# The two fullest experts of a mixture of experts, each in one item of up to 208 and 176 rows

## The edit

The two experts with most rows each get an item of their own, of up to 208 and 176 rows, between the fixed first item and the loops; their rows are taken out of the counts and ranks from which the other items are listed. In such a big item the first stage has the weights stationary: w_hi of 128 x 128 with the rows' high and low halves side by side moving (416 or 352 columns), then w_lo with the high half alone (208 or 176). The sums come out with the hidden dimension on the partitions, so there is no transpose; VectorE adds the two halves. In the second stage g is stationary as before, once for the first 128 rows (three passes) and once for the rest: 80 rows in three passes, or 48 rows with high and low halves side by side in 96 in two. The x of a big item is gathered with the tokens stationary and the selection matrix moving. Later items multiply 96 rows of zeros along in the second half of the y product.

```diff
+BIG = (208, 176)
+WIDE = max(BIG)
+FIXED = 1 + len(BIG)
+GROUPS = FE // 256
+BEHIND = 2
+
+
+def second_rows(b):
+    n = BIG[b] - P
+    return 2 * n if n <= SMALL else n
+
+
+def big_slots():
+    slots = []
+    for j in range(GROUPS + BEHIND):
+        if j < GROUPS:
+            slots += [("w1", j), ("w3", j)]
+        if j >= BEHIND:
+            slots.append(("w2", j - BEHIND))
+    return slots
+
+
+BIG_SLOTS = big_slots()
+assert len(BIG_SLOTS) == ES
+Y_BIG_AT = (1, 3)
+BIG_GATE_AT, BIG_NEXT_AT = 10, 13
+TAIL = ES - BEHIND - 1
...
-        x_m = sb("x_m", [P, 2, KC, P], F32R, at=moe)
+        x_all = sb("x_all", [P, KC * 2 * WIDE], F32R, at=moe)
+        x_m = x_all[:, 0:2 * KC * P].rearrange("p (s k n) -> p s k n", s=2, k=KC)
+        x_big = [x_all[:, 0:KC * 2 * w].rearrange("p (k n) -> p k n", k=KC) for w in BIG]
...
             with eng.Fori(0, MAX_SMALL) as d:
                 with eng.If(n_small > d):
-                    small(d + 1, eng.value_load(n_items[0:1, 1:2], min_val=0, max_val=MAX_LARGE) + d + 1)
+                    n_large = eng.value_load(n_items[0:1, 1:2], min_val=0, max_val=MAX_LARGE)
+                    small(d + 1, n_large + d + FIXED, n_large + d + 1)
                 eng.nop()
-            return eng.value_load(n_items[0:1, 3:4], min_val=0, max_val=LIST)
+            return eng.value_load(n_items[0:1, 3:4], min_val=0, max_val=LIST + FIXED)
...
+            def gather(width, chunks, at):
+
+                for k in chunks:
+                    for s, h in enumerate((h_tok_hi, h_tok_lo)):
+                        for i, (t0, tn) in enumerate(TILES):
+                            mm = pe.matmul(at(k)[:, s * width:(s + 1) * width], h[i][0:tn, k * P:(k + 1) * P], sel_m[0:tn, i, 0:width],
+                                           start=(i == 0), stop=(i == 2), skip_group_check=True)
+                return mm
+
+            def gather_big(b, part, first_bank):
+
+                pe.wait_ge(ev("big_sel_ready"), b + 1)
+                if part:
+                    pe.wait_ge(ev("big_x_ready"), 2 * b + 1)
+                mm = gather(BIG[b], range(4 * part, 4 * part + 4), lambda k: banks[:, first_bank + k % 4, :])
+                mm.then_inc(ev("big_x_filled"), 1)
+
+            def gather_large():
+
+                pe.wait_ge(ev("large_sel_ready"), 1)
+                for half in range(2):
+                    mm = gather(P, range(4 * half, 4 * half + 4), lambda k: banks[:, k // 2, k % 2 * 2 * P:(k % 2 + 1) * 2 * P])
+                    mm.then_inc(ev("large_rows_filled"), 1)
+
...
+            def big_unit(b, w, n, between=None):
+
+                kind, j = BIG_SLOTS[n]
+                width = BIG[b]
+                count = GROUPS * b + j
+                pe.wait_ge(ev("moe_lo_ready"), ES * w + n + 1)
+                hi, lo = w_unit(n)
+                if kind == "w2":
+                    pe.wait_ge(ev("big_g_lo_ready"), count + 1)
+                    if j == 0:
+                        pe.wait_ge(ev("moe_y_added"), 4 * w)
+                    g = big_g(b, j)
+
+                    def rows_of_first(t, h):
+                        c = slice(t * D + h * 512, t * D + (h + 1) * 512)
+                        first, first_low = g[:, t, 0:P], g[:, t, 2 * width - P:2 * width]
+                        for i, (x, y) in enumerate(((first, hi), (first, lo), (first_low, hi))):
+                            mm = pe.matmul(banks[:, 4 + h, :], x, y[:, c], start=(j == 0 and t == 0 and i == 0),
+                                           stop=(j == GROUPS - 1 and t == 1 and i == 2), skip_group_check=True)
+                        return mm
+
+                    def rows_of_second(t, h):
+                        c = slice(t * D + h * 512, t * D + (h + 1) * 512)
+                        rows = second_rows(b)
+                        if rows > width - P:
+                            passes = ((g[:, t, P:P + rows], hi), (g[:, t, P:P + rows], lo))
+                        else:
+                            second, second_low = g[:, t, P:width], g[:, t, width:width + rows]
+                            passes = ((second, hi), (second, lo), (second_low, hi))
+                        for i, (x, y) in enumerate(passes):
+                            mm = pe.matmul(banks[0:rows, 6 + h, :], x, y[:, c], start=(j == 0 and t == 0 and i == 0),
+                                           stop=(j == GROUPS - 1 and t == 1 and i == len(passes) - 1), skip_group_check=True)
+                        return mm
+
+                    for t in range(2):
+                        for h in range(2):
+                            mm = rows_of_second(t, h)
+                    if j == GROUPS - 1:
+                        mm.then_inc(ev("big_second_filled"), 1)
+                    for t in range(2):
+                        if t == 1 and between is not None:
+                            between()
+                        for h in range(2):
+                            mm = rows_of_first(t, h)
+                else:
+                    at = 0 if kind == "w1" else 2
+                    if j:
+                        pe.wait_ge(ev("big_h1_kept" if kind == "w1" else "big_h3_kept"), count)
+                    hi, lo = (x.rearrange("p (k n) -> p k n", k=KC) for x in (hi, lo))
+                    for m in range(2):
+                        c = slice(m * P, (m + 1) * P)
+                        for k in range(KC):
+                            pe.matmul(banks[:, at + m, 0:2 * width], hi[:, k, c], x_big[b][:, k, :],
+                                      start=(k == 0), stop=False, skip_group_check=True)
+                            mm = pe.matmul(banks[:, at + m, 0:width], lo[:, k, c], x_big[b][:, k, 0:width],
+                                           start=False, stop=(k == KC - 1), skip_group_check=True)
+                mm.then_inc(ev("moe_units_used"), 1)
+
+            def big_gate_rows(b, w):
+                rows = second_rows(b)
+                pe.wait_ge(ev("moe_gsel_ready"), w + 1)
+                for i, (t0, tn) in enumerate(TILES):
+                    pe.transpose(banks[:, 0, t0:t0 + tn], gsel_t[0:tn, i, :], ident[0:tn, 0:tn])
+                for i, (t0, tn) in enumerate(TILES):
+                    mm = pe.transpose(banks[0:rows, 1, t0:t0 + tn], gsel_second[0:tn, i, 0:rows], ident[0:tn, 0:tn])
+                mm.then_inc(ev("moe_gs_filled"), 1)
+
+            def big(b, w):
+                last = b == len(BIG) - 1
+                for n in range(ES):
+                    if n == 0:
+                        pe.wait_ge(ev("big_x_ready"), 2 * b + 2)
+                        if b == 0:
+                            pe.wait_ge(ev("small_x_ready"), 2)
+                        else:
+                            pe.wait_ge(ev("moe_gs_kept"), w)
+                    if n == ES - 1 and not last:
+
+                        def between():
+                            pe.wait_ge(ev("big_x_ready"), 2 * b + 4)
+                            big_gate_rows(b, w)
+
+                        big_unit(b, w, n, between)
+                    else:
+                        big_unit(b, w, n)
+                    if n in Y_BIG_AT:
+                        y_part(w - 1, Y_BIG_AT.index(n), second_rows(b - 1) if b else 0, b)
+                    if n == TAIL:
+                        pe.wait_ge(ev("big_h1_kept"), GROUPS * (b + 1))
+                        pe.wait_ge(ev("big_h3_kept"), GROUPS * (b + 1))
+                        if last:
+                            gather_large()
+                        else:
+                            gather_big(b + 1, 0, 0)
+                    if n == TAIL + 1:
+                        if last:
+                            pe.wait_ge(ev("large_x_ready"), 2)
+                            big_gate_rows(b, w)
+                        else:
+                            gather_big(b + 1, 1, 0)
 
             rows_small(0)
             cols_small(0)
 
-            last = items(pe, lambda: small(0, 0, first=True), small, large)
-            y_part(last, 0)
-            y_part(last, 1)
+            def fixed():
+                small(0, 0, 0, first=True)
+                for b in range(len(BIG)):
+                    big(b, b + 1)
+
...
+            def big(b, w):
+                last = b == len(BIG) - 1
+                width = BIG[b]
+                summed, lit, _linear, product = big_parts(b)
+                for n in range(ES):
+                    if b == 0 or n >= WBUF:
+                        cast(w, n)
+                    if n == WBUF - 1:
+                        keep_out(w - 1)
+                    kind, j = BIG_SLOTS[n - WBUF] if n >= WBUF else ("", 0)
+                    if kind == "w1":
+                        act.wait_ge(ev("big_h1_kept"), GROUPS * b + j + 1)
+                        act.activation(lit, summed, ACT.Silu).then_inc(ev("big_silu_ready"), 1)
+                    if kind == "w3":
+                        act.wait_ge(ev("big_g_ready"), GROUPS * b + j + 1)
```

(148 more changed lines are left out.)

187 lines of the change are left out of this document (114 added, 73 removed).

## The computation

```python
def _moe(h, w_router, b_router, w1, w3, w2):
    logits = (h @ w_router + b_router).astype(jnp.float32)
    top_l, top_e = lax.top_k(logits, MOE_TOPK)          # 2 of 8
    gates = jax.nn.softmax(top_l, axis=-1)
    ...
    def expert_group(args):
        xg, e = args
        return (jax.nn.silu(xg @ w1[e]) * (xg @ w3[e])) @ w2[e]
    ...
    return jax.ops.segment_sum(out[slot] * g_s[:, None].astype(h.dtype), t_s, num_segments=t)
```

## Baseline

| | |
|---|---|
| time, median of 3 | 1945.62 us (1945.17 to 1946.29) |
| span of the profiled execution | 1943.1 us |
| PE busy | 1800.4 us (93%) |
| DVE busy | 1506.6 us (78%) |
| ACT busy | 1198.8 us (62%) |
| DMA queue of the weights | 573.98 MB, 80.9% of 16 engines' span |
| loads of expert weights | 420 of 1,024 KB |
| expert stage | from about 700 us to the end |

### One profiled run, no edit

The page is one execution under the profiler, slowest core; times in us unless marked ns, Lnnn a source line. Parts: engine busy times, 40 slices in busy tenths (PEclk is TensorE's granted clock), DMA queues, the critical chain, the costliest instruction groups (busy, mean ns, idle before and its releaser), DMA issues.

```text
span 1943.1 us, 26608 instructions
## 1 busy us (share of the span) xinstructions
PE 1800.4 (93%) x9702; PEld 1437.7 (74%) x9702; DVE 1506.6 (78%) x1568; ACT 1198.8 (62%) x1115; POOL 18.2 (1%) x73
## 2 busy tenths in 40 slices
PE   7898799999999788999999999999899999999996
PEld 4666479998887666778777787787667676776764
DVE  4768464555798589888788787887989989898995
ACT  2233144434456268767666677677878778777883
POOL 1000000000000000000000000000000000000000
PEclk8889799999899879999999999999999999999999
DMA  9578876555725169999899798998999999999990
GB/s 336 205 279 291 297 244 200 186 177 181 232 90 208 53 233 381 379 333 345 328 336 365 285 357 317 332 355 322 389 383 388 396 385 386 380 392 381 387 385 23
DMA packets 221529, 579.24 MB, mean 298 GB/s; under 512 B 10479, under 2 KB 73399, under 8 KB 221438
## 3 DMA queue, kind: packets, MB, share of 16 engines
q1 hardware_dynamic: 220429, 573.98, 80.9%
q0 software_dynamic: 1024, 4.25, 0.7%
HBM read 574.79 MB, written 4.35 MB: 298 GB/s over the span
## 4 chain that ended last, share of the span: by engine, by line
PE 67%; DVE 15%; issue 8%; ACT 7%; DMA 2%; DVEq 1%; ACTq 0%; SPq 0%; PEldq 0%
PE banks L961 18%; PE banks L491 14%; PE banks L949 13%; DVE w_lo L1892 9%; ACT w_hi L1272 4%; PE banks L772 3%; PE banks L919 3%; PE banks L792 2%; PE banks L905 1%; PE banks L865 1%; DMA ring<-in_ada_w_dram 1%; PE banks L883 1%; PE banks L547 1%; PE banks L567 1%; PE banks L530 1%
## 5 line engine op out<-in xcount | busy, mean ns | idle before, releaser
L1892 DVE TENSOR_TENSOR w_lo<-ring,w_hi 128x2048 fp32r<-128x2048 f32 x420 | 949.8, 2289 | 166.1 <-ACT w_hi L1272 166.1
L1272 ACT CAST w_hi<-ring 128x2048 fp32r<-128x2048 f32 x420 | 797.5, 1910 | 291.4 <-PE banks L961 174.2
L961 PE MATMUL banks<-w_hi,x_s 128*128 128x512 f32 x672 | 279.5, 416 | 43.4 <-DVE w_lo L1892 39.7
L949 PE MATMUL banks<-w_hi,g_buf 128*128 128x512 f32 x784 | 286.8, 406 | 9.6 <-DVE w_lo L1892 8.5
L961 PE MATMUL banks<-w_hi,x_m 128*128 128x512 f32 x896 | 288.7, 398 | 0.6 <-DVE w_lo L1892 0.6
L961 PE MATMUL banks<-w_lo,x_s 128*128 128x512 f32 x672 | 267.0, 397 | 0.0
L949 PE MATMUL banks<-w_lo,g_buf 128*128 128x512 f32 x560 | 221.2, 395 | 0.0
L1424 DVE TENSOR_TENSOR w_lo<-ring,w_hi 128x1024 fp32r<-128x1024 f32 x124 | 143.8, 1204 | 84.2 <-ACT w_hi L1093 83.3
L961 PEld LDWEIGHTS banks<-w_hi,x_s 128*128 128x128 f32 x672 | 127.1, 189 | 105.6 <-DVE w_lo L1892 75.8
L1093 ACT CAST w_hi<-ring 128x1024 fp32r<-128x1024 f32 x124 | 121.5, 1031 | 127.7 <-PE banks L491 54.8
L961 PEld LDWEIGHTS banks<-w_hi,x_m 128*128 128x128 f32 x896 | 168.3, 188 | 41.2 <-DVE w_lo L1892 1.0
(11 more groups left out here) (377 smaller groups left out, 2042.8 us busy)
## 6 DMA issues: line engine op xcount, KB each, us to landing
ring<-in_moe_w_dram SPq DMA_DIRECT2D x420, 1024.0 KB, 6.9
ring<-in_ada_w_dram SPq DMA_DIRECT2D x48, 1024.0 KB, 7.4
ring<-in_ffn_w_dram SPq DMA_DIRECT2D x30, 1024.0 KB, 5.4
ring<-in_attn_w_qkv_dram SPq DMA_DIRECT2D x12, 1024.0 KB, 10.1
ring<-in_conv_w_pw_dram SPq DMA_DIRECT2D x12, 1024.0 KB, 11.9
ring<-in_cache_k_dram SPq DMA_DIRECT2D x16, 512.0 KB, 8.0
ring<-in_cache_v_dram SPq DMA_DIRECT2D x16, 512.0 KB, 6.5
ring<-in_attn_w_o_dram SPq DMA_DIRECT2D x4, 1024.0 KB, 8.0
```

The lines of the kernel that those rows point to most:

```text
L949: mm = pe.matmul(out_b[:, b, :], g, y, start=(p == 0 and t == 0 and i == 0), stop=(p == NCH - 1 and t == 2 * last + 1 and i == len(g_passe ...
L961: mm = pe.matmul(bk[:, b, :], x, y, start=(k == 0 and i == 0), stop=(k == KC - 1 and i == len(x_passes(k, hi, lo)) - 1), skip_group_check= ...
L1272: act.copy(w_unit(n)[0], ring[:, pos_of(n), :]).then_inc(ev("moe_hi_ready"), 1)
L1892: dve.tensor_tensor(lo, ring[:, pos_of(n), :], hi.bitcast(F32), ALU.subtract).then_inc(ev("moe_lo_ready"), 1)
```

## Forecast, written ahead of the run

TensorE was taken to bound the big items, the DMA the small ones. Two big items adding 416 us and routing 5, less 503 for the items removed, gave -82 us: 1,864 us, range 1,840 to 1,905.

## Timing with the edit

The edit saved 1.7% of the run time.

The changed kernel takes 1915.32 us (median of 4, 1913.89 to 1916.54) against 1945.95 us: ratio 0.9833, 95% interval 0.9814 to 0.9851. It is 31 us (1.7%) faster, where 82 were forecast.

A forecast was written before the change was run, and what follows sets the result against it.

The forecast's parts named there:

- Which items go, and that TensorE bounds the big ones: Expert stage: ten items become eight, three large and one small going out; TensorE, not DMA or VectorE, bounds a big item.
- That a large item takes 130 us, since two units follow the last wide matmul on its x at 1,318.6 us: Expert stage before: four large items from 813.6 to about 1,332 us, some 130 us each.
- A floor of 0.11 us for a narrow matmul, and 0.295 and 0.27 us for a pair: Big items' first stage: 0.185 and 0.16 us for 416 and 352 columns, plus 0.11 for 208 or 176; 448 pairs each.
- That narrow ones would not overlap: Slower case, chance 0.11: the big items' 896 narrow matmuls each hold TensorE 284 ns; items grow 156 us, to 2,020 us.
- Gathers, y products and item boundaries add about 10 to each: Big items: about 10 us each on top of 210 and 186 us of matmuls, 416 us together.
- Longer routing adds some 5 us: Routing on VectorE gets longer by some 5 us; the forecast column puts this in the first item, 124.2 us.
- That the small items keep their length of 113.5 us: Small items: 42 loads take 113.5 us with the DMA full at 388 GB/s; no growth was forecast.
- That the large item that stays keeps its length: The one remaining large item: still some 130 us; the forecast had no term for its growth.
- That the tail stays: After the last small item's x matmuls: no term for growth; the forecast column keeps 51.9 us.

## Looking back

### Why the prediction missed: the big items' own matmuls were priced right, their surroundings were not

**The main cause of the measured outcome.** The kernel became 31 us faster (29.4 between the two profiles) because three large items of 132.1 us and one small item of 113.9 us, 510 us together, were replaced by two big items of 232.6 and 212.0 us, bound by TensorE. That alone is 65.6 us. 36 us of it went again: the first item grew by 10.2 us, the remaining large one by 5.8, the four small ones by 13.3 in all and the tail by 7.6. Most of what fell short of the forecast lies in three things that the forecast took at too low a price or not at all: the gather's order, a second y product in every later item, and skipped loop iterations, the first and the last with a stretch of lower clock at them. With the three mended the kernel took 1877.1 us (ratio 0.9638, 0.9608 to 0.9669), 38 us less, against the forecast of 1,864.

**Which items go, and that TensorE bounds the big ones: right.** The loads fell from 420 to 336. In a big item TensorE is 100% busy at 208 GB/s. With the 896 matmuls of 208 and 176 columns taken out, the two items took 348.5 us instead of 444.6 and the kernel 1820.5 us.

**That a large item takes 130 us, since two units follow the last wide matmul on its x at 1,318.6 us: misread, to the forecast's disadvantage.** The next item starts at 1343.1, 24.5 us behind that matmul, and a large item took 132.1. What goes out was 510 us and not 503, so this step made the forecast 6 to 7 us too slow and hid as much of the misses below.

**A floor of 0.11 us for a narrow matmul, and 0.295 and 0.27 us for a pair: right in size.** The pairs come every 0.301 and 0.272 us. The 208 columns take 0.10 and the 176 take 0.08, so 0.11 was no floor for each alone; but the wide one beside them is 0.20 instead of the 0.186 that it takes alone, and the sum comes out. That narrow ones would not overlap, the way in which it could have been slower, did not happen.

**"Gathers, y products and item boundaries add about 10 to each": the step that failed first.** The two items took 444.6 us, not 416. Added up between the starts on the timelines, their gathers took 25.1 us, their y products 10.0, the transposes of the gate rows 1.9 and idle time 0.7: some 38 us where 20 were forecast. The second-stage matmuls took 5.5 us more than 616 x 0.233, part of them at the lower clock, and the pairs 4.6 more.

The gather (the matmuls that pick an item's rows of x out of all tokens) walks, for each chunk and half, over two tiles of 128 tokens and one of 8, with the tokens stationary, so that every third matmul has 8 rows: 24 matmuls took 5.3 us, 0.22 each. Ordered by tile they took 2.9 us, and the new order alone took the kernel to 1897.1 us. From 128 to 8 rows or back costs (0.67 - 3 x 0.11) / 2, about 0.17 us a change. This could be read before the change: the old gather of 512 columns took 1.07 us for three matmuls instead of 0.70. The Trainium skill, TensorEngine Tiling (Array Packing), section Key Properties, says that switching the tiling mode drains TensorE, not a change of tile within one mode. By that rule the trace agrees, if the 8-row operand counts as another mode, which no run here shows.

The slow gather had a second price. The granted clock stood at 1.00 before; now, in or behind most of the gathers, it fell to 0.50 (1.2 GHz), where 512 columns take 0.43 us instead of 0.23. What TensorE did before it fell was the stretch of short matmuls with a change of height at every third; it had no idle time there. In the mended order it stayed at 1.00 through the gathers of the first item and of big 0. But it still fell to half in the second of the two gathers that stand one behind the other at the end of big 1, 48 short matmuls, for 10 us; so some 5 us of this price remain (an estimate, from the granted clock of 0.77 and 0.72 in two windows of 10 us). The clock's fall goes with these stretches; what in them brings it down no run takes apart.

**"Longer routing adds some 5 us": the first item grew by more, and for another reason.** Its matmuls started at 693.8 us, where it was 694.4. But the item itself, which holds the first two gathers, took 129.4 us instead of 119.2. With the gathers mended it took 121.2, so that longer routing and two gathers in the better order cost 2.0 us together.

**That the small items keep their length of 113.5 us: wrong by 2.6 us each.** They took 113.9 us before and 116.5 after, 10.6 us in all for the four; another 2.7 us are the start of the first of them, at half clock behind the gap told below. The change adds 8 products with 96 zero rows to each, which hold TensorE for 3.6 us. The forecast held the DMA to be the only bound, since TensorE is idle 7% of the time and the DMA at 388 GB/s. With these products left out a small item took 114.1 us and the rate went from 379 to 385 GB/s. The work behind a load waits for a weight buffer that TensorE has to free: ScalarE's longest wait for one grew from 1.7 to 3.5 us with these products and was 1.7 again without them. That more than three buffers would make it up is not shown.

**That the large item that stays keeps its length: wrong by 5.8 us.** 2.3 of them are the gap told below, which grew from 0.76 us to 3.0. The other 3.5 fit the y product of the big item before it, which holds TensorE for the same 3.6 us more; no run leaves that out.

**That the tail stays: wrong by 7.6 us.** The same products stand bare behind the last item, partly at half clock: 52.6 us without them, 59.5 with. The skipped iterations have a share in it as well: 55.2 with the loops cut to the iterations that are used.

**Not thought of: the loops.** With one large and four small items the loops of eight skip seven and four iterations, not four and three. TensorE had nothing to do for 3.0 us between the large and the small items, with 6 us at half clock behind it, and for 2.1 us in the tail. With counts of 1 and 4 the gap was gone, and the large item, the small ones and the tail were 3.0, 2.0 and 4.3 us shorter. The median over the runs moved by 2 us only (ratio 0.9822 against 0.9833), less than the runs differ among themselves.

**What stays open:** why three of the profiles reach the first item at 700 to 702 us and the others at 694 to 695. The mended kernel is 13 us above the forecast; of that the trace puts 18 in the big items (433.7 against 416: gathers 17.0 us, y products 10.0, pairs 4.8 above their forecast) and 2.8 in the large one, less the 6 to 7 us that the items taken out were longer than forecast.

### What to carry to other kernels

When fewer, longer items replace many, price the glue as carefully as the items: what is done once for each item, what every other item now does as well, and what the loops skip. Look at the order of short matmuls for changes of the stationary tile's height, and bring those of one height together. A queue at its full rate beside an engine that is idle 7% of the time does not show that more work is free on that engine; with few buffers between them, an addition to either can show in large part. Take an item's length from one start to the next, not from its last matmul on one tile.

### What the hardware showed unexpectedly

- Changing between stationary operands of 128 and 8 rows cost about 0.17 us each way (24 matmuls in 5.3 us against 2.9); in a row of one kind such a matmul comes every 0.11 us, whether it has 128 or 8 rows.
- The granted clock fell from 1.00 to 0.50 at such stretches of short matmuls without any idle time of TensorE, and behind the 3.0 us gap; it stood at 0.50 for 3 to 7 us in most places, and for 13 us behind the two gathers that follow each other.
- Starting a sum in a bank while another sum in other columns of that bank was unfinished lost what the other had so far (the first output off by a relative 0.19; not so in an order without two unfinished sums in a bank). The Trainium skill, PSUM — Partial Sum Buffer, section The four PSUM rules, says that the first matmul of a sum clears the written bits over a whole zero region, not its own columns alone; the run agrees.
- An iteration of a loop whose condition is false cost TensorE's queue something under a microsecond: seven gave a gap of 3.0 us, four 0.76, none no gap.
